# Eight gate blocks of an input projection computed inside the heads loop instead of ahead of it

## The diff under test

The last eight blocks of `hg_in` leave the projection's loop. TensorE computes gate block n between `turn_values(n)` and `levels(n)`, into PSUM bank 1; the level products, which used banks 0 and 1 in turn, now all use bank 0, so that `levels(n)` waits until DVE has read those of head n - 1. ACT copies each gate block without Silu right after `tokens_out(n, 0)` and makes the high parts of the block two further on; DVE makes one low part after each `attend`. One Silu over all eight heads (128 x 2304) follows head 6 on ACT. The output of a head is now scaled by its gain alone, and DVE multiplies by the gates in four pairs near the end of the loop. Apart from that, all low parts of `u` blocks are made with one instruction for a block; before, only those made inside `topk` were, and the others took two.

```diff
@@ scalar engine
-            copy_out("hg_in", proj1, ACT.Silu, (6, 8))
+            def gate_out(n):
+                at = HG_IN - HG_HEADS + n
+                act.wait_ge(half_done, 2 * (SPLIT["hg_in"] + at + 1))
+                act.activation(proj1[:, 24 + n, :], ps[:, 1, 0:T], ACT.Copy).then_inc(lin_free, 1)
+                split_high("hg_in", at // RING, at % RING, ahead=2)
...
             tokens_out(0, 0)
+            gate_out(0)
             tokens_out(0, 1)
...
                     tokens_out(n + 1, 0)
+                    gate_out(n + 1)
...
                 square_out(n)
+                if n == HG_HEADS - 2:
+                    act.wait_ge(lin_free, LINEAR["hg_out"])
+                    act.activation(proj1[:, 24:32, :], proj1[:, 24:32, :], ACT.Silu).then_inc(gates_made, 1)
@@ vector engine
-            def split_low(name, i, s, whole=False):
+            def split_low(name, i, s):
                 if (nxt := after(name, i, s)) is not None:
-                    (low_whole if whole else low)(nxt[0], nxt[2], (s + 1) % 4)
+                    (low_whole if nxt[2][0] == "u" else low)(nxt[0], nxt[2], (s + 1) % 4)
...
-                    while owed[0] >= 1900 and fed[0] < HG_IN:
+                    while owed[0] >= 1900 and fed[0] < HG_IN - HG_HEADS + 1:
...
-                    dve.scalar_tensor_tensor(out=gate, in0=ps[:, 6, 0:T], scalar=hg_gain[:, n:n + 1], in1=gate,
-                                             op0=ALU.mult, op1=ALU.mult).then_inc(o_gated, 1)
+                    dve.tensor_scalar(proj1[:, 16 + n, :], ps[:, 6, 0:T], hg_gain[:, n:n + 1], None, ALU.mult).then_inc(o_gated, 1)
+                def gated(c):
+                    dve.wait_ge(gates_made, 1)
+                    dve.wait_ge(o_gated, 2 * c + 2)
+                    pair = proj1[:, 16 + 2 * c:18 + 2 * c, :]
+                    return dve.tensor_tensor(pair, pair, proj1[:, 24 + 2 * c:26 + 2 * c, :], ALU.mult)
...
                 for n in range(HG_HEADS):
                     attend(n)
+                    if n + 1 < HG_HEADS:
+                        split_low("hg_in", fed[0] // RING, fed[0] % RING)
+                        fed[0] += 1
...
+                for c in range(3):
+                    gated(c)
                 close(HG_HEADS - 1)
+                link(gated(3))
@@ tensor engine, hgrn
-                    if n > 1:
-                        pe.wait_ge(lev_free, n - 1)
+                    if n > 0:
+                        pe.wait_ge(lev_free, n)
...
+                def gate(n):
+                    at = HG_IN - HG_HEADS + n
+                    if n > 0:
+                        pe.wait_ge(lin_free, LINEAR["hg_in"] + at)
+                    for k in range(KC):
+                        if k % 4 == 0:
+                            pe.wait_ge(low_ready, 2 * (SPLIT["hg_in"] + at) + k // 4 + 1)
+                        ins = three(ps[:, 1, 0:T], operand("hg_in", at % RING), slice(k * P, k * P + P), hs[:, 0, k, :], hs[:, 1, k, :],
+                                    k == 0, k == KC - 1)
...
                     turn_values(n + 1)
+                    gate(n + 1)
                     levels(n + 1)
                     turn_keys(n + 1)
```

More of the change, by code:

```diff
@@ L328, in trunk @@
         s_landed, s_stored = [sem(f"s_landed{j}") for j in range(2)], [sem(f"s_stored{j}") for j in range(2)]
+        gates_made = sem("gates_made")
         tok_full, tok_out = sem("tok_full"), sem("tok_out")
@@ L579, in step @@
                     split_high(name, i, s, ahead=2, parts=(1,))
-                    split_high(name, i, s, ahead=3, parts=(0,))
+                    if not (name == "hg_in" and isinstance(i, int) and 4 * i + s == HG_IN - HG_HEADS - 1):
+                        split_high(name, i, s, ahead=3, parts=(0,))
                 section(act, name, step, first=first, groups=groups)
@@ L1241, in attend @@
                     dve.wait_ge(lev_full, n + 1)
-                    near = ps[:, n % 2, 0:384].rearrange("p (c l i) -> p c l i", c=2, l=6)
+                    near = ps[:, 0, 0:384].rearrange("p (c l i) -> p c l i", c=2, l=6)
                     by_level = h_near
-                    nears = ps[0:32, n % 2, 384:480].rearrange("p (l i) -> p l i", l=3)
+                    nears = ps[0:32, 0, 384:480].rearrange("p (l i) -> p l i", l=3)
                     dve.tensor_tensor(by_level, near, lev_mask[:, None, :, :].broadcast_to([P, 2, 6, GROUP]), ALU.mult)
@@ L1267, in close @@
                     dve.wait_ge(o_full, n + 1)
-                    gate = proj1[:, 24 + n, :]
-                    dve.scalar_tensor_tensor(out=gate, in0=ps[:, 6, 0:T], scalar=hg_gain[:, n:n + 1], in1=gate,
-                                             op0=ALU.mult, op1=ALU.mult).then_inc(o_gated, 1)
+                    dve.tensor_scalar(proj1[:, 16 + n, :], ps[:, 6, 0:T], hg_gain[:, n:n + 1], None, ALU.mult).then_inc(o_gated, 1)
[4 more added lines that the diff above has]
+                    return dve.tensor_tensor(pair, pair, proj1[:, 24 + 2 * c:26 + 2 * c, :], ALU.mult)
                 dve.wait_ge(lin_free, LINEAR["hg_in"] + 4 * RING)
@@ L1289, in hgrn @@
                 decayed(0)
-                while fed[0] < HG_IN:
+                while fed[0] < HG_IN - HG_HEADS + 1:
                     split_low("hg_in", fed[0] // RING, fed[0] % RING)
@@ L1316, in hgrn_norm @@
                             dve.wait_ge(spread_full, n + 1)
-                            ins = dve.tensor_tensor(h[:, n, :], proj1[:, 24 + n, :], ps[:, 2 + n % 4, 0:T], ALU.mult)
+                            ins = dve.tensor_tensor(h[:, n, :], proj1[:, 16 + n, :], ps[:, 2 + n % 4, 0:T], ALU.mult)
                         ins.then_inc(h_ready, 1)
@@ L1336, in feed @@
                 def feed():
-                    split_low(f"u{l}", fed[0] // 4, fed[0] % 4, whole=True)
+                    split_low(f"u{l}", fed[0] // 4, fed[0] % 4)
                     fed[0] += 1
@@ L1667, in linear @@
                         linear_step(name, src)(0, s)
-                    section(pe, name, linear_step(name, src), groups=(1, COUNT[name] // RING))
+                    section(pe, name, linear_step(name, src), groups=(1, (COUNT[name] - (HG_HEADS if name == "hg_in" else 0)) // RING))
                 else:
@@ L1879, in levels @@
                                 a, b = factors(lev, slice(t0 + GROUP * g, t0 + GROUP * g + GROUP))
-                                pe.matmul(ps[GROUP * g:GROUP * g + GROUP, n % 2, lo:lo + GROUP], a, b, start=True, stop=True, skip_group_check=True)
+                                pe.matmul(ps[GROUP * g:GROUP * g + GROUP, 0, lo:lo + GROUP], a, b, start=True, stop=True, skip_group_check=True)
                     for j, lev in enumerate((5, 6, 7)):
                         a, b = factors(lev, slice(T_PROMPT, T))
-                        pe.matmul(ps[0:32, n % 2, 384 + 32 * j:416 + 32 * j], a, b, start=True, stop=True, skip_group_check=True)
+                        pe.matmul(ps[0:32, 0, 384 + 32 * j:416 + 32 * j], a, b, start=True, stop=True, skip_group_check=True)
                     if n > 1:
@@ L1930, in outputs @@
                     ins.then_inc(o_full, 1)
-                pe.wait_ge(lin_free, LINEAR["hg_out"])
+                def gate(n):
[7 more added lines that the diff above has]
+                                    k == 0, k == KC - 1)
+                        if k % 4 == 3:
+                            ins.then_inc(half_done, 1)
+                pe.wait_ge(lin_free, LINEAR["hg_out"] - HG_HEADS)
                 turn_values(0)
+                gate(0)
                 levels(0)
@@ L1946, in hgrn_norm @@
                 pe.wait_ge(lev_free, HG_HEADS)
+                pe.wait_ge(lin_free, LINEAR["hg_out"])
                 for i in range(2):
```

## The computation

```python
def _hgrn2_mixer(h, S0, layer, w_in, lower_bounds, norm_g, w_out):
    proj = h @ w_in                                # 1024 x 4096: q, f, i, g
    q, f, i, g = jnp.split(proj, 4, axis=-1)
    q = silu(q); fg = lb + (1 - lb) * sigmoid(f)
    logf, kk, iv = log(fg), 1 - fg, i              # 8 heads of 128
    o, S = _gla_chunked(q, kk, iv, logf, S0, 64)   # decayed attention with a state
    o = _rmsnorm(o, norm_g).reshape(N, L, HG_DIM) * silu(g)
    return o @ w_out, S
```

## The kernel as it stood

| | |
|---|---|
| time, median of 3 (lowest to highest) | 2309.82 us (2307.88 to 2312.63) |
| time of the profiled execution | 2308.56 us |
| its span | 2306.8 us |
| PE busy | 2196.4 us, 95% |
| DVE busy | 1756.2 us, 76% |
| ACT busy | 1202.2 us, 52% |
| high part, half a block (L559, ACT) | 630 ns |
| low part, half a block (L906, DVE) | 688 ns |
| low part, whole block (L912, DVE) | 1217 ns |
| ACT copy of 128x288 out of PSUM (L630) | 0.41 us |

### Profiler output for the unedited kernel

The page is one execution under the profiler, slowest core; times in us unless marked ns, Lnnn a source line. Parts: engine busy times, 40 slices in busy tenths (PEclk is TensorE's granted clock), DMA queues, the critical chain, the costliest instruction groups (busy, mean ns, idle before and its releaser), DMA issues. The chain is left out here.

```text
span 2306.8 us, 56961 instructions
## 1 busy us (share of the span) xinstructions
PE 2196.4 (95%) x18892; PEld 2093.0 (91%) x18892; DVE 1756.2 (76%) x3957; ACT 1202.2 (52%) x2458; POOL 237.5 (10%) x249
## 2 busy tenths in 40 slices
PE   6999899999999999999899788999999999999998
PEld 4888899999999999999798568999999998999997
DVE  3547469997998678887746656499989995788876
ACT  4324454455555455555556434565565554555554
POOL 2001002330000001210000110011200000022100
PEclk9989999999999999999999569999999999999999
DMA  9756569997555779986443124489975557799964
GB/s 353 253 179 235 183 218 367 369 377 247 166 170 185 274 242 321 321 289 229 145 152 122 56 83 156 135 295 301 319 243 163 167 172 261 229 312 320 313 230 135
DMA packets 200478, 535.37 MB, mean 232 GB/s; under 512 B 22320, under 2 KB 88032, under 8 KB 199232
## 3 DMA queue, kind: packets, MB, share of 16 engines
q1 hardware_dynamic: 165888, 401.81, 51.4%
q0 software_dynamic: 34496, 132.36, 17.1%
HBM read 489.87 MB, written 44.21 MB: 232 GB/s over the span
## 5 line engine op out<-in xcount | busy, mean ns | idle before, releaser
L1623 PE MATMUL ps<-hs,spl 128*128 128x256 f32 (+1 forms) x3936 | 1143.8, 291 | 50.6 <-issue 19.9
L1624 PE MATMUL ps<-hs,spl 128*128 128x256 f32 (+1 forms) x3936 | 1130.6, 287 | 0.0
L1625 PE MATMUL ps<-hs,spl 128*128 128x256 f32 (+1 forms) x3936 | 1128.1, 287 | 0.0
L559 ACT ACTIVATE spl<-raw 128x512 fp32r<-128x512 f32 x984 | 614.5, 630 | 517.1 <-PE ps L1625 492.8
L1623 PEld LDWEIGHTS ps<-hs,spl 128*128 128x128 f32 x3936 | 754.2, 192 | 85.5 <-issue 52.6
L906 DVE TENSOR_TENSOR spl<-raw,spl 128x512 fp32r<-128x512 f32 x840 | 564.7, 688 | 313.5 <-ACT spl L559 303.1
L1624 PEld LDWEIGHTS ps<-hs,spl 128*128 128x128 f32 x3936 | 753.6, 191 | 0.2
L1625 PEld LDWEIGHTS ps<-hs,spl 128*128 128x128 f32 x3936 | 751.5, 191 | 0.0
L1623 PE MATMUL ps<-hs,tail 128*128 128x256 f32 x1024 | 291.9, 285 | 3.5 <-ACT acts L689 2.4
L1624 PE MATMUL ps<-hs,tail 128*128 128x256 f32 x1024 | 290.1, 283 | 0.0
L1625 PE MATMUL ps<-hs,tail 128*128 128x256 f32 x1024 | 288.4, 282 | 0.0
(11 more groups left out here) (284 smaller groups left out, 2114.2 us busy)
## 6 DMA issues: line engine op xcount, KB each, us to landing
raw<-in_peer_u SPq DMA_DIRECT2D x256, 512.0 KB, 4.5
raw<-in_peer_v SPq DMA_DIRECT2D x256, 512.0 KB, 4.3
act_spill<-acts SPq DMA_DIRECT2D x256, 128.0 KB, 4.1
acts<-act_spill SPq DMA_DIRECT2D x256, 128.0 KB, 3.8
oh<-in_ada_w POOLq DMA_DIRECT2D x48, 512.0 KB, 6.4
big<-in_ada_w POOLq DMA_DIRECT2D x8, 2048.0 KB, 10.5
raw<-in_peer_wq SPq DMA_DIRECT2D x32, 512.0 KB, 3.5
raw<-in_hg_w_in SPq DMA_DIRECT2D x32, 512.0 KB, 3.5
```

The lines of the kernel that those rows point to most:

```text
L559: act.activation(operand(name, slot)[:, 0, cols], raw[:, slot, cols], ACT.Copy).then_inc(high_ready, 1)
L1623: pe.matmul(out, weights[:, 0, cols], high, start=start, stop=False, skip_group_check=True)
L1624: pe.matmul(out, weights[:, 0, cols], low, start=False, stop=False, skip_group_check=True)
L1625: return pe.matmul(out, weights[:, 1, cols], high, start=False, stop=stop, skip_group_check=True)
```

## Measured

Change in run time: +0.19%.

The changed kernel takes 2312.57 us (median of 20 runs, 2306.46 to 2319.44) where the kernel before takes 2307.86 us (20 runs, 2304.05 to 2314.48): a ratio of 1.0019, 95% interval 1.0010 to 1.0027, or 4.7 us more. It is a small loss, clear of the noise.

The account below looks back on a forecast made before the run. TensorE was taken to set the end while `hg_in` streams, with DVE's `decayed(0)` next limiting the heads' start; -13 + 4 + 8 + 7 + 3 - 3 = +6 us gave 2315 us, range 2301 to 2326 us.

Parts of the forecast that it names:

- The heads start 13 us earlier, as `decayed(0)` of DVE sets it: Ahead of the heads: 25.1 us of TensorE freed, but `levels(0)` needs `decayed(0)`, at about 1241 us; some 13 us earlier.
- The first heads lose 4 us: At the first heads: gate 1 stands before `levels(1)` on a TensorE that has just idled; about 4 us lost.
- The two pairs lose 4 us each, 8 us: In the two pairs that make later factors: ACT's 1.7 us and DVE's 1.4 us a head lie on the handoff; 8 us.
- Gates 6 and 7 cost 3 to 4 us each, 7 us: In the last heads, 9.6 us apart and ended by TensorE's outputs: gates 6 and 7 cost 7 us.
- The one Silu costs 3 us: On ACT ahead of `far_out(7)`: a Silu of 2.1 us and a table load of 1.3 us, taken as 3 us.
- 3 us back for a higher clock: In the heads' loop: denser TensorE work should be granted full speed more often; 3 us taken off.
- The strongest way to the other side, full clock through the loop and 2302 us,: In the loop: gates keep TensorE at full clock; only the Silu and half the pairs' cost remain; no separate chance given.
- Whole low parts in `u` give nothing: In `u`: whole low parts free DVE time where TensorE is the limit, so they give nothing.

Follow-up runs that it names:

- a second trace of the same heads: The changed kernel with the low parts of `u` made as before, two instructions for a block outside of `topk`: 2312.62 us, ratio 1.0015 to the kernel before.
- the second trace of the heads before: The kernel before with nothing but whole low parts in all of `u`: 2308.59 us, ratio 0.9998 to the kernel before.

## Review

### Why the prediction was right, and what each step of it measured

Forecast were 2315 us, or 5.2 us more than the 2309.8 us known then; measured were 2312.57 us, 4.7 us more than before (ratio 1.0019, 1.0010 to 1.0027). The side, the size and the range held. The likeliest case, slower by over 0.2% with a chance of 0.50, did not quite come: 0.19% is inside the band of 0.2%, which had 0.20. Behind the sum several terms were off and offset each other, so that a total within 1 us is partly luck.

**Main cause.** Taking eight gate blocks out from ahead of the heads freed 25.1 us of TensorE, but only 10.9 us of it reached the start of the heads, since DVE's factors of the first pair come next in line; and inside the heads 12.9 to 15.1 us came back, most of it in three places: TensorE's time for the last two gates (3.9 to 5.1 us), the one Silu ahead of head 7 (3.4 us), and the pairs of heads that make factors (4.7 to 5.1 us). With the Silu moved behind the last head's states the kernel took 2308.08 us, level with before (0.9996, 0.9987 to 1.0005); with three quarters of gates 6 and 7 left out it took 2305.82 us, and with three quarters of all gates left out 2302.44 us.

- *The heads start 13 us earlier, as `decayed(0)` of DVE sets it.* The mechanism was right, the size a little high: `attend(0)` came 10.9 us earlier. TensorE stood 9.85 us, waiting for DVE. Two things took the difference. The factor work behind block 25's low parts, estimated at 11 us, took 12.4 us (1231.31 to 1243.73 us), because GpSimd's first multiply now starts at 1231.40 us and not, as before, behind the projection at 1255.29 us: beside it six subtractions of DVE took 5.53 us, where the same six took 3.91 us before. And after its idle time TensorE ran at 1.2 GHz (granted clock 0.50, before 1.00), so that from the first matmul of `levels(0)` to `attend(0)` it took 3.2 us instead of 2.1 us. (The low parts that stand between 1230.2 us and the end of `decayed(0)` in the kernel before are those of five gate blocks, not six; the 11 us were counted without them.) That DVE is the next limit shows also in the kernel before with three quarters of those eight blocks left out: `attend(0)` came only 2.8 us earlier, though there a lower clock took its part too.
- *The first heads lose 4 us.* From `attend(0)` to `attend(1)` they lost 0.9 us (1.5 us in a second trace of the same heads). Gate 1 did cost about what was said: ACT's factors for the next pair let DVE start on them 13.3 us after the start of `attend(0)`, where it had been 11.1 us, although ACT no longer had the table load of 1.28 us at 1257.69 us. That is 2.3 to 3.5 us, depending on how much of the load was waited for. What the step left out is DVE's share: the factors behind it took 6.5 us instead of 7.9 us, since GpSimd held up one of their multiplies by 1.7 us before and by only 0.3 us in the changed kernel.
- *The two pairs lose 4 us each, 8 us.* Measured are 4.7 to 5.1 us for both, and 3.0 to 3.4 us against the second trace of the heads before. The step took ACT's 1.7 us and DVE's 1.4 us a head as lying on the handoff. DVE's did: from `attend(1)` to the output of head 0 it took 1.2 us more, and from `attend(3)` to the output of head 2 it took 2.9 us more, 1.7 us of it a holdup by GpSimd. ACT's did not add: the outputs of heads 0 and 1 stay 13.19 us apart in both, because DVE had waited 1.30 us for TensorE behind the state update, and that wait is gone. TensorE's own time for the gates added little here: with three quarters of every gate left out, the stretch from `attend(1)` to `attend(5)` was 1.3 us shorter, less than the 1.7 us of the holdup that did not occur there.
- *Gates 6 and 7 cost 3 to 4 us each, 7 us.* From `attend(5)` to the output of head 6 it took 29.0 us in the fastest run, 30.2 us in a typical one and 33.1 us with the Silu moved, which changes nothing in this stretch; the heads of before took 25.1, 24.0 and 24.0 us in three traces. So it grew by 4 to 9 us. Leaving out three quarters of those two blocks won 6.7 us between the medians. The term was well sized.
- *The one Silu costs 3 us.* It cost 3.4 us: 1.28 us for the table load and 2.12 us for the Silu, between the square of head 6 and `far_out(7)`. For the load, the Trainium skill ("ScalarE: Activation LUTs", What ACT_TABLE_LOAD costs) states 1283 ns and a drain of 1380 ns, 2.66 us for each switch of sets. The trace agrees on the load and shows no such drain: the load begins 0.02 us after the activation ahead of it ends, and the Silu begins 0.01 us after the load.
- *3 us back for a higher clock.* The direction was right: from `attend(0)` to the output of head 7 the granted clock rose from 0.63 to 0.77 (0.74 in the typical trace). What it is worth couldn't be separated, as the stretches named above already hold it. It does not pay for the blocks: with three quarters of them left out it fell to 0.66 and the time fell too. Added up, the stretches give 2.0 to 4.2 us without any such term, where the sum of the forecast without it was 9 us; the 3 us made up for first heads and pairs that were priced too high.
- *The strongest way to the other side, full clock through the loop and 2302 us,* did not come: the clock stayed at 0.50 in several windows of 4 us, at 1280 to 1292 us among them.
- *Whole low parts in `u` give nothing.* No effect was seen: alone in the kernel before they gave 0.9998 (0.9984 to 1.0011), and taken back out of the changed kernel 1.0015 (1.0004 to 1.0026) against 1.0019. Up to about 0.1% could hide there.

What stays open: what a raised clock alone is worth, and whether a kernel with the late Silu and gates 6 and 7 placed earlier would be faster; neither was tried.

### What to carry to other kernels

When work is taken from in front of a loop, ask which engine comes next in line there, and count its remaining work from the rows: 25.1 us freed on TensorE were worth 10.9 us, because DVE was almost as long. Ask too what else starts earlier by it: GpSimd's first multiply did, and cost DVE 1.6 us. Work moved into a loop of handoffs was nearly free on TensorE only where TensorE had waited; the last iterations, which have no factors of a later pair to wait for, paid for theirs nearly in full. A single operation collected "for all" (one Silu in place of eight) needs a place where its engine waits anyway: 3.4 us ahead of the last head's copies cost 3.4 us, and behind them nothing.

### What the runs showed of the hardware

A DVE operation of two inputs can be held up by GpSimd. In the kernel before, DVE's timeline has three equal multiplies, the third of which takes 2.12 us:

```profile
1267.75 0.43 DVE L1230 TENSOR_TENSOR big<-big 128x256 f32<-128x256 f32 x1 [8.88 <-ACT big L787]
1268.09 0.42 DVE L1231 TENSOR_TENSOR big<-big 128x256 f32<-128x256 f32 x1
1268.43 2.12 DVE L1230 TENSOR_TENSOR big<-big 128x256 f32<-128x256 f32 x1
```

and GpSimd's timeline of the same kernel has one multiply over just that time:

```profile
1268.12 2.14 POOL L523 TENSOR_TENSOR oh<-big,acts 32x1024 f32<-32x1024 f32 x1 [10.94 <-PE ps L1912]
```

In the changed kernel the same thing fell into `distances(3)`, whose seven subtractions took 6.13 us in place of 4.43 us (DVE's timeline, then GpSimd's):

```profile
1300.38 6.13 DVE L1225 TENSOR_TENSOR big<-big 128x512 f32<-128x512 f32 x7
```

```profile
1300.02 2.20 POOL L524 TENSOR_TENSOR oh<-big,acts 32x1024 f32<-32x1024 f32 x1 [8.58 <-PE ps L1936]
```

Those are 1.7 us of what the pairs lost. Where it falls is partly chance: a second trace of the heads of before had 6.13 us there too, and in the kernel with the late Silu two low parts of half a block took 2.99 us instead of 1.29 us beside a multiply of GpSimd. The six subtractions of 5.53 us ahead of the heads were the same in all five traces with the gates inside the loop. The Trainium skill ("SBUF — State Buffer", SBUF: two separate sides) says that a VectorE operation with two SBUF inputs and a GpSimd operation that reads SBUF share a pair of ports under an exclusive lock, so that one of them fully blocks; by that rule the DVE multiply waits for GpSimd's end, and the trace agrees: 2.12 us instead of 0.42 us, ending 0.29 us after GpSimd.

The granted clock fell from 1.00 to 0.84 and then 0.50 while TensorE stood idle from 1233.9 to 1243.8 us, so the heads of the changed kernel start at 1.2 GHz where those of before start at 2.4 GHz (1.00 in the stretch from 1252 to 1260 us). That cost 1.1 us up to `attend(0)`. The Trainium skill ("TensorE: Matmul & The Clock Gate", Part 1: The HAM clock gate) describes half rate as the state that idleness brings back, and the trace agrees. The same instructions in the late heads took 29.0, 30.2 and 33.1 us from `attend(5)` to the output of head 6 in three traces, a spread as large as the whole effect of the change. The granted clock over just these stretches was 0.88, 0.83 and 0.85, so it does not follow the order of the times; 1.7 us of the longest is the holdup of the low parts named above, and the rest is not explained by these traces.
